# State updates before the output projection groups in a hybrid decoder's recurrence pass

**Profiler page.** The page is one execution under the profiler, slowest core; times in us unless marked ns, Lnnn a source line. Parts: engine busy times, 40 slices in busy tenths (PEclk is TensorE's granted clock), DMA queues, the critical chain, the costliest instruction groups (busy, mean ns, idle before and its releaser), DMA issues. The chain is left out here.

```text
span 2428.9 us, 30121 instructions
## 1 busy us (share of the span) xinstructions
PE 2293.7 (94%) x11552; PEld 2031.9 (84%) x11552; DVE 695.4 (29%) x1514; ACT 434.9 (18%) x998; POOL 177.5 (7%) x300
## 2 busy tenths in 40 slices
PE   7999999999999999999999999979999598989997
PEld 4899999999999998888888889868778477777775
DVE  7102423322101101101102323143344344445543
ACT  7110000001111111111111011133232122222221
POOL 0001000001000005000000000010000122222210
PEclk9999999999999999999999999989999799999998
DMA  7321101102212213212212292174354567777875
GB/s 272 77 75 41 49 12 47 49 12 75 85 47 91 82 47 88 80 47 80 80 47 82 82 49 80 50 256 138 114 156 128 150 162 166 188 158 185 189 136 87
DMA packets 253580, 245.40 MB, mean 101 GB/s; under 512 B 66840, under 2 KB 202752, under 8 KB 253456
## 3 DMA queue, kind: packets, MB, share of 16 engines
q1 hardware_dynamic: 209360, 163.91, 27.5%
q10 hardware_dynamic: 37648, 66.54, 8.4%
q0 software_dynamic: 6448, 13.22, 1.9%
HBM read 158.76 MB, written 84.85 MB: 100 GB/s over the span
## 5 line engine op out<-in xcount | busy, mean ns | idle before, releaser
L563 PE MATMUL bank<-xh,wh 128*128 128x424 f32 (+1 forms) x1640 | 581.3, 354 | 6.3 <-DVE wl L525 5.5
L564 PE MATMUL bank<-xl,wh 128*128 128x424 f32 (+1 forms) x1640 | 580.8, 354 | 0.0
L565 PE MATMUL bank<-xh,wl 128*128 128x424 f32 (+1 forms) x1640 | 580.2, 354 | 0.0
L563 PEld LDWEIGHTS bank<-xh,wh 128*128 128x128 f32 x1640 | 308.8, 188 | 16.1 <-DVE wl L525 9.1
L563 PE MATMUL bank<-wh,xh 128*128 128x512 f32 x816 | 317.6, 389 | 1.6 <-DVE wl L525 0.9
L564 PE MATMUL bank<-wl,xh 128*128 128x512 f32 x816 | 317.4, 389 | 0.0
L565 PE MATMUL bank<-wh,xl 128*128 128x512 f32 x816 | 317.4, 389 | 0.0
L564 PEld LDWEIGHTS bank<-xl,wh 128*128 128x128 f32 x1640 | 309.3, 189 | 5.4
L565 PEld LDWEIGHTS bank<-xh,wl 128*128 128x128 f32 x1640 | 308.9, 188 | 4.9
L533 DVE CAST wh<-raw 128x512 fp32r<-128x512 f32 (+1 forms) x136 | 55.5, 410 | 798.5 <-PE bank L565 793.4
L563 PEld LDWEIGHTS bank<-wh,xh 128*128 128x128 f32 x816 | 153.2, 188 | 34.0 <-DVE wl L525 2.3
(11 more groups left out here) (236 smaller groups left out, 2429.6 us busy)
## 6 DMA issues: line engine op xcount, KB each, us to landing
raw<-in_w_in SPq DMA_DIRECT2D x128, 256.0 KB, 4.1
scr_tm<-stage ACTq DMA_DIRECT2D x96, 256.0 KB
raw<-scr_qk SPq DMA_DIRECT2D x16, 1024.0 KB, 6.9
m_oz<-scr_tm SPq DMA_DIRECT2D x32, 512.0 KB, 6.9
scr_qk<-stage ACTq DMA_DIRECT2D x48, 212.0 KB
xin<-in_x_prompt SPq DMA_DIRECT2D x16, 512.0 KB, 3.9
x_res<-in_x_prompt SPq DMA_DIRECT2D x16, 512.0 KB, 3.3
scr_acc<-x_res SPq DMA_DIRECT2D x16, 512.0 KB, 4.5
```

The costliest lines, as they stand in the source:

```text
L563: pe.matmul(out, ah, bh, start=(k == 0), stop=False)
L564: pe.matmul(out, ah, bl, start=False, stop=False)
L565: mm = pe.matmul(out, al, bh, start=False, stop=(k == KD - 1))
```

**Starting point.**

| what | before |
|---|---|
| time, median of 3 (lowest to highest) | 2428.76 us (2419.42 to 2433.47) |
| the profiled execution: time, span | 2430.68 us, 2428.9 us |
| mean granted TensorE clock | 0.974 |
| busy share: TensorE, VectorE, ScalarE, GpSimd | 94%, 29%, 18%, 7% |
| first to last prompt state update | 1911 to 2377 us |

**Task.**

```python
# per head, chunk by chunk
S = einsum(q, k) * exp(Dm - m_t)
num = w_inter * (q @ C) + S @ v
h = num / max(|den|, exp(-m_t))
C = w_C * C + (w_s * k)^T @ v          # state update
# then
y = concat([mlstm, conv, attention]) @ w_out
out = rms_norm(x + y) * g_final
```

**Change tried.** In each tile all state updates (16 in an odd tile, 8 in an even one) are issued on TensorE first, and then the 16 groups of the projection of the preceding tile. No operation is added or removed, and the order on the other engines is as before.

```diff
             if u is not None:
                 unit_numerator(u)
-                for j in range(16):
-                    update(t, j)
-                    for g in parts[j:j + 1]:
-                        out_part(t - 1, g)
-            else:
-                for j in range(8):
-                    update(t, j)
-                    for g in parts[2 * j:2 * j + 2]:
-                        out_part(t - 1, g)
+            for j in range(16 if u is not None else 8):
+                update(t, j)
+            for g in parts:
+                out_part(t - 1, g)
             if t + 1 < NT:
                 turn_keys(t + 1)
                 scores(t + 1)
```

**Effect.** The kernel now needs 1.5% more time.

| what | before | after |
|---|---|---|
| time, median (lowest to highest) | 2425.02 us (2419.42 to 2433.47), 4 runs | 2462.16 us (2457.36 to 2468.38), 4 runs |
| ratio to before, 95% interval | | 1.0152 [1.0111, 1.0193] |
| the profiled execution: time, span | 2430.68 us, 2428.9 us | 2468.38 us, 2466.6 us |
| mean granted TensorE clock | 0.974 | 0.970 |

The account below looks back on a forecast made before the run. TensorE bounds the recurrence pass, except where a VectorE sum waits for late data. Eight tile pairs, at 7 and 1 us, add about 64 us; a 27.5 us wait vanishes; net 30 to 35 gives 2460 us, range 2430 to 2492.

Parts of the forecast that it names:

- 7 us on TensorE in an odd tile: Odd tile: last update ends about 2140.8, then 16 groups (11.2 us) run to about 2152, where before both ended near 2145.
- the 0.9 us forecast: Odd tile: the final norm waits for the scale that GpSimd ends at 2132.4, so it starts only 0.9 us earlier.
- The pace of the two banks: Updates alone: a round trip through two PSUM banks, about 0.6 us each, from a 0.43 us matmul pair and 0.48 us VectorE step.
- only 1 us in an even tile: Even tile: the norm comes after all matmuls that TensorE needs, so only 1 us is added.
- TensorE's wait for the residual sum: TensorE's 27.5 us wait, for data late behind a store and its loads, shrinks to nothing as TensorE arrives later.
- the loop of gating, store and loads: Even tile: the norm starts at 2177.0 after a 4.63 us wait for GpSimd, not updates, so this store loop doesn't shorten.
- the forecast's strongest way to not slower: Tiles with early inputs: gating ends some 5 us sooner, stores and loads start sooner, odd tile's gaps prove half: about 2425 us.
- 27.5 less 8: Even tiles: the 27.5 us wait for the residual sum goes, against 1 us added in each of eight pairs' even tiles.
- against 64: Cost over eight pairs of tiles, 7 us per odd tile and 1 us per even tile: about 64 us.
- the forecast's own terms: Whole pass: about 64 us added, against the 27.5 us wait that vanishes; given as net about 30 to 35 us.

**Why the prediction was right.**

The forecast was 2460 us (2430 to 2492), slower. The measured median is 2462.16 us against 2425.02, a ratio of 1.0152 [1.0111, 1.0193]. The direction and the main cause held. The cost and the gain were both set too low, by about 19 us each, and a third claim was wrong; that the sum came out within 3 us is luck.

**The main cause.** In an odd tile 16 state updates go through two PSUM banks in turn: TensorE fills a bank, VectorE adds it to the state and so empties it. In VectorE's program the final norm stands behind the sixth update and the gating behind the eighth. Before, groups of the output projection gave TensorE other work in that time. The change left it none, and the 16 groups came only afterwards: in one odd tile updates and groups took 14.6 and 11.6 us, one after the other, where before both together took 18.4. TensorE waited 2.0 us behind the norm and 1.4 behind the gating there. With the norm and the gating alone moved behind the last update, and TensorE's order as changed, the kernel took 2418.68 us, a ratio of 1.0006 instead of 1.0152, and most odd tiles 32.0 us instead of 36.5 to 39.3. With two groups before each of the last eight updates of an odd tile the ratio was 1.0014. With the groups back between the updates in odd tiles alone it was 0.9991, and in even tiles alone 1.0134, so the loss lies in odd tiles.

**The forecast put 7 us on TensorE in an odd tile.** Too small: odd tiles grew from 28.7 to 30.4 us to 36.5 to 39.3, 9.1 us in the mean of six. The norm started 12.6 us into the tile and not 13.5, just the 0.9 us forecast. But updates came at 0.64 us and not 0.6, the granted clock was left out of the sum (0.88 in the updates of one odd tile, 1.00 when the norm and the gating were out of the way), and three odd tiles began their updates 3 to 4 us late, for a cause that stays open. The pace of the two banks was in the sum rightly, as the smaller share: four banks instead of two brought the ratio to 1.0089 only, and with the norm and the gating out of the way most odd tiles stayed 3.2 us above the 28.8 of before.

**It added only 1 us in an even tile.** Too small: an unstalled even tile took 24.1 us before and 25.9 to 26.0 after, 1.9 us. In 0.8 of them TensorE, with no groups to do, waited at the third update for VectorE's first.

**It let TensorE's wait for the residual sum, a VectorE step whose data a DMA brings late, shrink to nothing as TensorE arrives later, and took the 27.5 us listed for that wait as the gain.** The wait went away in the even tiles, and this is shown: with the updates ahead in odd tiles only, even tiles in their old order took 24.0 to 24.1 us each, without the stall. Its worth was mis-sized. Of the 27.5 us 2.9 stand behind the last tile, before and after. The seven even tiles had stood 46 us above 24.1 us each (214.8 less 168.7): 24.6 in that wait, 8.0 where the next tile's scores waited for the last state update, and the rest in matmuls at a lower granted clock (in one stalled tile 0.90, and busy for 26.09 us against 24.00 without a stall). Of the 46 us 13 came back as the 1.9 above. So even tiles gave back 33 us, where the forecast had 27.5 less 8.

**It held that the loop of gating, store and loads doesn't shorten in the even tile.** Wrong. The forecast read the norm's late start there, 28.4 us into a stalled tile, as GpSimd's own lateness. It was part of the same stall. Without late data and in the old order (updates ahead in odd tiles only) the norm starts about 15.4 us into most even tiles and the gating ends at about 21; with the updates ahead there too, at 12.2 and 16 to 17. An earlier gating was the mechanism of the forecast's strongest way to not slower. Alone it buys little: with the updates ahead in even tiles only, VectorE's wait for the late data was 15.2 us in the trace, against 44.2 before, but the ratio is 0.9991 [0.9969, 1.0014], no gain clear of the noise.

The sum held since the two errors met: the cost was 83 us (70 in odd tiles and the ends, 13 in even tiles) against 64, the gain 46 against 27.5. Both come to a net of 37; the forecast's own terms make 36.5, which it put at 30 to 35.

**What to carry to other kernels.**

Filler work between matmuls and the engine that empties their banks hides not only the pace of that engine but every longer operation that stands in its queue among them. Before you pull the filler out, look at what the emptying engine does between two of its steps, and move that behind the last one; here that took the ratio from 1.0152 to 1.0006, where two further banks took it to 1.0089. And a wait in the list of waits is the price at one engine: compare whole tiles with and without the stall to see what it costs.

**What the runs showed of the hardware.**

TensorE's granted clock stayed at 1.00 through 10 us of updates at a pace of 0.64 us (norm and gating moved behind). In an odd tile of the changed kernel, where TensorE stood 2.0 and 1.4 us idle among such updates, it was 1.00 until just behind the second wait and then, for about 3 us, 0.50, the lower of its two levels (1.2 of 2.4 GHz). By windows (the length first, then each engine's busy time, then the granted clock, which is the third figure from the end):

```profile
2140.30:2150.90 10.60, 6.76 (x26) 3.31 (x22) 8.28 (x21) 3.01 (x10) 2.67 (x6) 1.00 0.48 78
2151.00:2154.00 3.00, 3.00 (x8) 1.76 (x8) 1.45 (x3) 0.00 (x0) 0.00 (x0) 0.50 0.89 221
```

With four banks, and idle times of 2.74 and 1.44 us, the lower clock reached into the groups that follow, and these took 12.7 us instead of 11.6. But such idle times do not always bring it: with the updates ahead in odd tiles only, one odd tile stood idle for 0.83, 1.58 and 1.44 us, and its updates ran at 1.00. It took 35.4 us, where the other five took 36.8 to 37.3.

```profile
2253.00:2266.60 13.60, 9.47 (x37) 4.89 (x33) 10.16 (x26) 3.00 (x10) 2.69 (x6) 1.00 0.45 52
```

In three of the eight odd tiles of the changed kernel's trace an engine stood still for no reason that the program gives. In the one from 2196.0 the last numerator matmul ends at 2202.84 and VectorE's instruction before at 2203.7; VectorE, which waits only for that matmul, goes on at 2206.64:

```profile
2202.22 0.62 PE L1640 MATMUL bank<-m_s_v,m_s_sw 128*8 128x257 f32 x8
```

```profile
2206.64 0.16 DVE L1878 COPY m_s_den<-bank 128x1 f32<-128x1 f32 x1 [2.97 <-remote]
```

With the norm and the gating moved behind, TensorE stood 2.7 and 1.6 us at this place in two odd tiles. In the changed kernel one packet of an instruction queue is moved between 2205 and 2207 us, and the same holds around the end of the stillness in another of the three:

```profile
q8 instruction: 1, 0.02, 5.9%
```

The Trainium skill, "Runtime: NRT & Kernel Launch", section "Instruction fetch mechanics", says that an engine's sequencer fetches its instructions in 16 KiB blocks through a DMA queue of its own. That these two tiles waited for such a block, held up among the unit's small transfers, would fit the times; no run tested it, and it stays open.
